# Thirds in the last gated chunk, and both weight units in turn at the mixers' exits, in a two-layer decoder step

## The edit

For the last gated chunk of each ffn (`ups_last`, `convs_last`, and the last lines of GpSimd's `pool_ffn`), the value half's up product is taken third by third, and so are its way through ScalarE, VectorE and GpSimd and the start of the last down product. For this the last group is taken out of the loops of TensorE, ScalarE and VectorE. In `chunk_pair`, the last third takes A0 and A1 in turn. The normed pieces at the mixer's exit have twelve places (`piece`, four rows of three thirds) in place of four; for even k ScalarE shifts a piece in place and GpSimd makes `h_hi` of it by a copy, where before ScalarE wrote `h_hi` and GpSimd did the shift over again. The sample columns' work on VectorE is moved ahead.

```diff
+        def piece(c, k):
+            n = 8 * c + k
+            b = n // 4 % NC
+            return ada_all[:, n % 4, b * CW:(b + 1) * CW]
...
         def chunk_pair(e, ph, i):
...
             for c in range(NC):
                 e.wait_ge(tail_out, 6 * i + 2 * c + 2)
-                for own in ((A0,), (A1,)) if c == 2 else ((A0, A1),):
-                    for kk in range(KD):
-                        if c == 0 and kk == 4:
-                            tail_sum(e, i, 2)
-                        part(c, kk, own)
+                for kk in range(KD):
+                    if c == 0 and kk == 4:
+                        tail_sum(e, i, 2)
+                    part(c, kk)
...
             def hi(c, ks):
...
-                    nc.scalar.activation(h_hi[:, k, chunk(c)], ada_bufs[k % 4][:, chunk(c)], ACT.Identity,
-                                         bias=mod[:, q_shift + k, 0:1]).then_inc(h_hi_done, 1)
+                    dst, done = (h_hi[:, k, chunk(c)], h_hi_done) if k % 2 else (piece(c, k), h_aff)
+                    nc.scalar.activation(dst, piece(c, k), ACT.Identity, bias=mod[:, q_shift + k, 0:1]).then_inc(done, 1)
...
             def pre(c, ks):
                 e.wait_ge(wide_sb, at_sum(i, c))
                 for k in ks:
-                    if k >= 4:
-                        e.wait_ge(h_ready[k % 2], 20 * i + 8 + 4 * c + k // 2 - 1)
+                    if 8 * c + k >= 12:
+                        e.wait_ge(h_ready[k % 2], 20 * i + 8 + (8 * c + k - 12) // 2 + 1)
...
             lo(1, (5, 7))
+            e.wait_ge(wide_sb, at_sum(i, 2))
+            samples(0)
             pre(2, range(4))
-            samples(0)
-            lo(2, (1, 3))
+            lo(2, (1,))
+            samples(1)
             pre(2, range(4, KD))
-            samples(1)
-            lo(2, (5, 7))
+            lo(2, (3, 5, 7))
 
         def pool_tail_lo(e, i, q_shift):
             for c in range(NC):
                 for k in range(0, KD, 2):
-                    buf = ada_bufs[k % 4][:, chunk(c)]
-                    e.wait_ge(h_hi_done, 40 * i + 16 + 8 * c + k + 1)
-                    e.tensor_scalar(buf, buf, mod[:, q_shift + k, 0:1], None, ALU.add).then_inc(lo_pre, 1)
-                    e.wait_ge(lo_pre, 12 * i + 4 * c + k // 2 + 1)
-                    e.tensor_tensor(h_lo[:, k, chunk(c)], buf, h_hi[:, k, chunk(c)].bitcast(F),
+                    e.wait_ge(h_aff, AFF_AT[i] + 4 * c + k // 2 + 1)
+                    e.tensor_copy(h_hi[:, k, chunk(c)], piece(c, k)).then_inc(hi_even, 1)
+                    e.wait_ge(hi_even, 12 * i + 4 * c + k // 2 + 1)
+                    e.tensor_tensor(h_lo[:, k, chunk(c)], piece(c, k), h_hi[:, k, chunk(c)].bitcast(F),
                                     ALU.subtract).then_inc(h_ready[0], 1)
...
         def pool_ffn(e, l):
...
-            z_lo_part(NJ - 1, 1)
+            for c in range(NC):
+                e.wait_ge(ff["zh"], NJ + c)
+                cs = slice(c * CW, (c + 1) * CW if c < 2 else TP)
+                last = e.tensor_tensor(z_lo[1][:, cs], cv[1][:, cs], z_hi[1][:, cs].bitcast(F), ALU.subtract)
...
+                last.then_inc(ff["zl"], 1)
...
+            def ups_last(j, job):                                  # ScalarE; out, z_part: one third each
...
+                out(0)
+                e.wait_ge(ff["conv"][0], j + 1)
+                nc.scalar.activation(cv[0][:, :], cv[0][:, :], ACT.Silu).then_inc(ff["silu"], 1)
+                out(1)
+                e.wait_ge(used[D1], n_split(ph, D1, NG - 1) + 1)
+                z_part(0)
+                out(2)
+                z_part(1)
+                z_part(2)
...
+            def convs_last(j, ch):                                 # VectorE
+                for w in range(2):
+                    for c in range(NC) if w else (None,):
+                        cp, n = (conv_part(c), j + c + 1) if w else (slice(0, UC), j + 1)
+                        e.wait_ge(ff["op1"][w], n)
...
             def down(f, job, last=False):                          # TensorE
...
+                    for c in range(NC):
+                        e.wait_ge(ff["zl"], 2 * f + 2 + c)
+                        for m in range(ahead):
+                            mm = half(m, 1, (c,))
+                            if c == 2:
+                                mm.then_inc(ff["dn"], 1)
...
+            def ups_last(k, job):                                  # TensorE
+                product(e, ph, A0, k, 0, job, h_hi, h_lo)
...
+                for c in range(NC):
+                    for kk in range(KD):
+                        for q, (w, a) in enumerate(((w_hi, h_hi), (w_hi, h_lo), (w_lo, h_hi))):
+                            mm = e.matmul(bank[3 + c][:, 0:CW], w[A1][:, kk * P:(kk + 1) * P], a[:, kk, chunk(c)],
+                                          start=(kk == 0 and q == 0), stop=(kk == KD - 1 and q == 2))
+                    mm.then_inc(last_up if c < 2 else used[A1], 1)
...
-            down(NG - 1, 6 * NG - 4 + jb)
+            with e.Fori(0, (NG - 3) // 2) as i:
+                group(i)
+            group((NG - 3) // 2, last=True)
+            down(NG - 1, 6 * NG - 4 + jb, last=True)
```

More of the change, by code:

```diff
@@ L286, in product_pair @@
                     if q == 0:
-                        e.wait_ge(h_hi_done, H_AT[a_n] + kk + 1)
+                        e.wait_ge(h_hi_done, HI_AT[a_n] + kk + 1)
                     elif q == 2:
@@ L382, in program @@
         dve = sem("dve")
-        lo_pre = sem("h_shifted")
-        H_AT = (0, 8, 40, 48)
+        hi_even = sem("h_hi_even")
+        H_AT, HI_AT, A_AT, AFF_AT = (0, 8, 40, 48), (0, 8, 28, 36), (0, 8, 28, 36), (16, 44)
         SUM_AT, VAL_AT, SQ_AT = (0, 1, 2, 6, 10), (0, 1, 5, 9), (0, 8, 28, 48)
@@ L486, in act_ada @@
                                      scale=gain[:, k, 0:1], bias=mod[:, q_shift + k, 0:1]).then_inc(h_aff, 1)
-                e.wait_ge(h_aff, 8 * a + k + 1)
+                e.wait_ge(h_aff, A_AT[a] + k + 1)
                 e.wait_ge(h_smp, (0, 8, 10, 18)[a] + k + 1)
@@ L492, in split_lo @@
         def split_lo(e, a, k, buf):
-            e.wait_ge(h_hi_done, H_AT[a] + k + 1)
+            e.wait_ge(h_hi_done, HI_AT[a] + k + 1)
             e.tensor_tensor(h_lo[:, k, :], buf[k % len(buf)][:, :], h_hi[:, k, :].bitcast(F), ALU.subtract
@@ L536, in program, with conv_part @@
         copies = sem("copies")
+        last_up, u_last = sem("last_up_parts"), sem("last_up_out")
+        def conv_part(c):
+            return slice(c * CW, (c + 1) * CW if c < 2 else UC)
         ff_load, ff_state = sem("ffn_tables"), sem("ffn_state")
@@ L589, in chunk_pair, with part @@
                 e.wait_ge(split[w_s], n_split(ph, w_s, 0) + 1)
-            def part(c, kk, own):
+            def part(c, kk):
                 for q, (w, a) in enumerate(((w_hi, h_hi), (w_lo, h_hi), (w_hi, h_lo))):
                     if q == 0:
-                        e.wait_ge(h_hi_done, 40 * i + 16 + 8 * c + kk + 1)
+                        e.wait_ge((hi_even, h_hi_done)[kk % 2], (12, 28)[kk % 2] * i + (0, 16)[kk % 2] + 4 * c + kk // 2 + 1)
                     elif q == 2:
                         e.wait_ge(h_ready[kk % 2], 20 * i + 8 + 4 * c + kk // 2 + 1)
-                    for w_s in own:
+                    for w_s in (A0, A1):
                         mm = e.matmul(bank[3 * w_s + c][:, 0:CW], w[w_s][:, kk * P:(kk + 1) * P], a[:, kk, chunk(c)],
@@ L674, in tail_lo @@
         def tail_lo(e, i, q_shift, c, k):
-            e.wait_ge(h_hi_done, 40 * i + 16 + 8 * c + k + 1)
-            e.scalar_tensor_tensor(h_lo[:, k, chunk(c)], ada_bufs[k % 4][:, chunk(c)], mod[:, q_shift + k, 0:1],
+            e.wait_ge(h_hi_done, 28 * i + 16 + 4 * c + k // 2 + 1)
+            e.scalar_tensor_tensor(h_lo[:, k, chunk(c)], piece(c, k), mod[:, q_shift + k, 0:1],
                                    h_hi[:, k, chunk(c)].bitcast(F), ALU.add, ALU.subtract).then_inc(h_ready[k % 2], 1)
@@ L707, in pre @@
                 for k in ks:
-                    if k >= 4:
-                        e.wait_ge(h_ready[k % 2], 20 * i + 8 + 4 * c + k // 2 - 1)
+                    if 8 * c + k >= 12:
+                        e.wait_ge(h_ready[k % 2], 20 * i + 8 + (8 * c + k - 12) // 2 + 1)
                     cs = slice(c * CW, min((c + 1) * CW, TP))
-                    e.scalar_tensor_tensor(ada_bufs[k % 4][:, cs], x[:, k, cs], gain[:, k, 0:1], rstd[:, cs],
+                    e.scalar_tensor_tensor(piece(c, k)[:, 0:cs.stop - cs.start], x[:, k, cs], gain[:, k, 0:1], rstd[:, cs],
                                            ALU.mult, ALU.mult).then_inc(h_pre, 1)
@@ L723, in samples @@
                     ch(e.tensor_tensor(as_seq(tsam), as_seq(tsam), per_seq(gain[:, :, 1:9]), ALU.mult))
[L724 to L727, removed]
+                for par in range(2):
+                    e.wait_ge(h_ready[par], 20 * i + 8 + 4 + 2 * half)
+                lo = (half + 2) * CW - TSAM
```

(117 more changed lines are left out.)

## The computation

```python
def _conv_ffn(h, hist, w_up, cw, cb, w_down):
    u = h @ w_up                                          # 1024 -> 2 x 2816
    full = jnp.concatenate([hist.astype(u.dtype), u], axis=1)
    y = _dwconv(full, cw) + cb
    g, v = jnp.split(y, 2, axis=-1)
    return (jax.nn.silu(g) * v) @ w_down, full[:, -(CONV_F_WIDTH - 1):]

        # in _trunk, for each layer
        x = x + g_m * out                                 # the mixer's result
        h = _rmsnorm(x, p['norm_ffn'][l]) * (1 + sc_f) + sh_f
        out, nh = _conv_ffn(h, hist_f[l], p['f_wup'][l], p['f_cw'][l], p['f_cb'][l], p['f_wdown'][l])
        x = x + g_f * out
```

## Where the time went without the edit

| | |
|---|---|
| profiled execution, its own time | 2634.73 us |
| its span | 2632.9 us |
| TensorE busy | 2474.8 us (94%) |
| VectorE busy | 1272.8 us (48%) |
| ScalarE busy | 945.5 us (36%) |
| GpSimd busy | 963.0 us (37%) |
| mean granted TensorE clock | 0.97 |
| chain that ended last, by engine | PE 81%, DVE 7%, issue 5% |

### Profiler output for the unedited kernel

The page is one execution under the profiler, slowest core; times in us unless marked ns, Lnnn a source line. Parts: engine busy times, 40 slices in busy tenths (PEclk is TensorE's granted clock), DMA queues, the critical chain, the costliest instruction groups (busy, mean ns, idle before and its releaser), DMA issues.

```text
span 2632.9 us, 40178 instructions
## 1 busy us (share of the span) xinstructions
PE 2474.8 (94%) x15995; PEld 2324.3 (88%) x15995; DVE 1272.8 (48%) x1505; ACT 945.5 (36%) x2212; POOL 963.0 (37%) x529
## 2 busy tenths in 40 slices
PE   4899988999999999999899998798999999999996
PEld 2777768989999999999889797688999999999996
DVE  2788885554444443444472214657533343343335
ACT  3311114433434433334363113623433334334344
POOL 1333224464433344344333320145544434334330
PEclk7999999999999999999999999988999999999998
DMA  7467640104444343332311426411111111111101
GB/s 285 153 197 226 201 153 33 56 17 164 164 164 164 134 146 131 124 122 80 110 68 47 154 100 190 159 49 40 65 49 36 38 49 42 48 49 41 49 25 72
DMA packets 91787, 275.98 MB, mean 105 GB/s; under 512 B 27808, under 2 KB 37728, under 8 KB 89824
## 3 DMA queue, kind: packets, MB, share of 16 engines
q1 hardware_dynamic: 91616, 273.42, 30.4%
HBM read 237.25 MB, written 63.00 MB: 114 GB/s over the span
## 4 chain that ended last, share of the span: by engine, by line
PE 81%; DVE 7%; issue 5%; POOL 2%; ACT 2%; DMA 2%; SPq 0%; POOLq 0%; DVEq 0%; ACTq 0%
PE bank L273 51%; PE bank L1823 17%; PE bank L292 2%; PE bank L2049 2%; PE bank L320 1%; POOL w_lo L259 1%; DVE ada_all L711 1%; PE bank L553 1%; PE bank L1851 1%; PE bank L2148 1%; PE bank L415 1%; PE bank L2116 1%; ACT logits L1304 1%; DMA w_raw<-in_ws 1%; PE bank L402 1%
## 5 line engine op out<-in xcount | busy, mean ns | idle before, releaser
L273 PE MATMUL bank<-h_hi,w_hi 128*128 128x352 f32 x2784 | 607.2, 326 | 18.5 <-issue 8.6
L273 PE MATMUL bank<-h_hi,w_lo 128*128 128x352 f32 x2784 | 600.5, 323 | 0.0
L273 PE MATMUL bank<-h_lo,w_hi 128*128 128x352 f32 x2784 | 599.8, 323 | 0.0
L259 POOL TENSOR_TENSOR w_lo<-w_raw,w_hi 128x1024 fp32r<-128x1024 f32 x182 | 487.1, 2678 | 126.7 <-ACT w_hi L1364 113.2
L1464 DVE SCALAR_TENSOR_TENSOR cv<-u,cwb,cv 128x1072 f32<-128x1072 f32 x88 | 150.6, 1712 | 753.5 <-ACT cv L1236 753.5
L273 PEld LDWEIGHTS bank<-h_hi,w_hi 128*128 128x128 f32 x2784 | 473.0, 189 | 45.0 <-issue 31.5
L273 PEld LDWEIGHTS bank<-h_hi,w_lo 128*128 128x128 f32 x2784 | 478.2, 188 | 0.0
L273 PEld LDWEIGHTS bank<-h_lo,w_hi 128*128 128x128 f32 x2784 | 473.2, 188 | 0.0
L255 POOL CAST w_hi<-w_raw 128x1024 fp32r<-128x1024 f32 x168 | 202.4, 1205 | 610.0 <-DMA w_raw<-in_ws 373.8
L510 ACT ACTIVATE tb<-bank,mod 128x352 f32<-128x352 f32 x546 | 258.1, 544 | 236.8 <-PE bank L1823 169.5
L1104 POOL TENSOR_TENSOR z_lo<-cv,z_hi 128x1024 fp32r<-128x1024 f32 x44 | 110.6, 2513 | 472.0 <-ACT z_hi L1254 472.0
(11 more groups left out here) (291 smaller groups left out, 2688.0 us busy)
## 6 DMA issues: line engine op xcount, KB each, us to landing
w_raw<-in_ws SPq DMA_DIRECT2D x182, 512.0 KB, 5.6
w_mod<-in_wm SPq DMA_DIRECT2D x72, 512.0 KB, 6.0
out_kvs<-in_cache SPq DMA_DIRECT2D x8, 4088.0 KB, 20.0
w_modf<-in_wm SPq DMA_DIRECT2D x40, 512.0 KB, 4.1
shifts<-full SPq DMA_DIRECT2D x128, 129.5 KB, 2.5
kb<-in_att SPq DMA_DIRECT2D x18, 512.0 KB, 6.1
w_raw<-in_att SPq DMA_DIRECT2D x18, 512.0 KB, 5.1
x<-in_xt SPq DMA_DIRECT2D x8, 1056.0 KB, 10.4
```

The costliest lines, as they stand in the source:

```text
L259: e.tensor_tensor(w_lo[s][:, :], w_raw[s][:, :], w_hi[s][:, :].bitcast(F), ALU.subtract).then_inc(split[s], 1)
L273: mm = e.matmul(bank[3 * b + c][:, 0:CW], w[s][:, kk * P:(kk + 1) * P], a[:, kk, c * CW:(c + 1) * CW], start=(kk == 0 and q == 0), stop=(k ...
```

## A guess before measuring

The matrix engine, busy 94% of the span, was taken as the bound. 13 us at the loop ends plus 9 at the mixer entries made 22 us, some lost to handovers, giving 2618 us, between 2606 and 2632.

## Measured

The kernel now needs 1.1% less time.

The kernel took 2606.9 us, the median of four runs (2605.23 to 2608.59), against 2636.98 us for the kernel before in the same comparison: a ratio of 0.9887 (95% interval 0.9871 to 0.9903), 30 us less. The profiled execution took 2605.23 us, its span is 2603.4 us (before 2632.9), and the mean granted clock is 0.975 (before 0.97).

The account below looks back on a forecast made before the run.

Parts of the forecast that it names:

- the exits: Entry after each mixer: second unit's matmuls fill gaps and GpSimd's waits shrink; 4.5 us each, 9 us in all.
- the loop ends: End of each ffn loop: the matrix engine's wait for z_lo of the last gated chunk shrinks; 6.5 us each, 13 in all.
- the late pass: Mixer exits: second unit's 30 matmuls after all h arrived, about 7 and 6 us; taken in turn, most fill gaps.
- the chain of the last third: Loop ends: from the up product's bank to z_lo, about 10.5 us with whole passes, put at 5.5 us in thirds.
- the wait left over: Loop ends: the matrix engine's wait for z_lo, about 7.65 us each before, shrinks to under 1 us.
- the loss to the next bank: Loop ends: against the gain, the next down product finds its bank about 1 us later.
- shorter waits for GpSimd's h_lo: Mixer exits: these waits, 7.1 us, shrink as GpSimd's addition becomes a plain copy and buffers are no longer awaited.
- The extra hop through GpSimd: Rival: h_hi's extra hop and smaller pieces delay h and z, unrolled group awaits instructions; about 2645 us, slower at 0.04.

## Afterwards

### Why the prediction was right, and where a term was too small

The forecast was 2618 us between 2606 and 2632, faster; the kernel took 2606.9 us, 30 us less than the kernel before. The main cause is that two kinds of standstill of the matrix engine went away, in about equal parts: by the traces of before and after, the exits of the two mixers are 7.5 and 7.7 us shorter and the ends of the two loops 7.6 and 8.0 us (of the 7.7, about 1.3 is a clock that happened to be lower before). The forecast had 9 us for the exits and 13 for the loop ends. So the direction and both places were right, but the gain was forecast at about 20 us, and the time lies only 0.9 us above the lower end of the range: both terms were too small, that of the exits above all.

**The loop ends: right, a little low.** The forecast put the chain of the last third at 5.5 us, the wait left over at under 1 us, and the loss to the next bank at 1 us. The trace shows 5.5 us, no wait at the first end and 0.8 us at the second, and for the bank 1.4 us at the first end and 1.1 at the second. With the last chunk taken whole again, and all else as changed, the wait of 7.5 us came back and the two ends took 7.0 and 7.6 us longer. The missing part is the clock: behind the old wait the granted clock was 0.93 on average over 24 us, between its two levels of 1.2 and 2.4 GHz, and 7% of 24 us is 1.7 us; in the profile after the change it is 1.00. The Trainium skill, in "TensorE: Matmul & The Clock Gate", section "What's actually happening", says that the throttled clock is the default and activity releases it. The trace agrees in so far as 7.4 us of idle time stood ahead of the lower clock. But the clock does not always stay up where that idle time is gone: with the thirds and only a part of the new exits (the order of the two units, or the twelve places and GpSimd's copy), it fell at the second end all the same, and that end gained 6.5 us, the forecast's own figure, in place of 8.0.

**The exits: direction right, the step on the late pass wrong.** The forecast put 4.5 us on each exit. It named first the second unit's pass over the last third, most of whose matmuls were to fill the gaps, and only then shorter waits for GpSimd's h_lo. With the thirds kept and only the order of the two units changed, exit and following products got 1.4 and 2.1 us shorter. With the twelve places and GpSimd's copy, and the order as before, they got 5.4 and 6.0 us shorter; with both 7.0 and 6.2. The larger part was when h arrived. From the timeline of the kernel before, its last piece:

```profile
537.35 1.01 DVE L711 SCALAR_TENSOR_TENSOR ada_all<-x,gain,rstd 128x320 f32<-128x320 f32 x2 [0.85 <-POOL h_lo L770]
...
543.01 0.93 POOL L770 TENSOR_TENSOR h_lo<-ada_all,h_hi 128x352 fp32r<-128x352 f32 x1
```

and from the timeline of the kernel after:

```profile
535.00 3.15 DVE L685 SCALAR_TENSOR_TENSOR h_lo<-ada_all,mod,h_hi 128x352 fp32r<-128x352 f32 x3
...
536.66 1.10 POOL L779 TENSOR_TENSOR h_lo<-ada_all,h_hi 128x352 fp32r<-128x352 f32 x1
```

Before, VectorE waited for GpSimd to hand a buffer back, and the last h_lo was there at 543.94, 57.35 us into the exit. After, it is there at 538.15, 52.80 us into an exit that begins 1.24 us earlier. That is 4.55 of the 7.5 us. The other 2.9 us is what follows the arrival: 6.96 us before, most of it the second unit's pass at a granted clock of 0.66, and 4.02 us after, of which 1.4 us is a new wait for ScalarE to empty a bank.

**The extra hop through GpSimd, the feared loss, cost nothing that the traces show.** GpSimd became faster instead. The groups of the kernel before, by line and form:

```profile
L768 POOL TENSOR_SCALAR ada_all<-ada_all,mod 128x352 f32<-128x352 f32 x24 | 33.0, 1373 | 49.0 <-ACT h_hi L647 49.0
...
L770 POOL TENSOR_TENSOR h_lo<-ada_all,h_hi 128x352 fp32r<-128x352 f32 x24 | 23.1, 964 | 2.0
```

and of the kernel after:

```profile
L779 POOL TENSOR_TENSOR h_lo<-ada_all,h_hi 128x352 fp32r<-128x352 f32 x24 | 26.0, 1085 | 1.9
...
L777 POOL CAST h_hi<-ada_all 128x352 fp32r<-128x352 f32 x24 | 16.3, 678 | 51.7 <-ACT ada_all L657 51.7
```

An even piece takes 1.76 us of GpSimd in place of 2.34. With the shift put back alone, exit and following products took 2.8 and 2.9 us longer: 1.3 us in the exit, at whose end the engine waited 1.9 us for the next weights, which GpSimd splits behind its last h_lo, and 1.5 us behind it, where the granted clock was 0.85.

**What the forecast left out.** The stretches between exit and loop end, with one loop turn less in each layer, got 0.9 and 1.2 us shorter; but in the runs of single parts, which have one turn less too, they were from 1.6 us shorter to 1.2 us longer, so it is not shown that the turn gave this. About 1.3 us of the second exit's gain was a lower clock in the one execution of the kernel before that was profiled. Against these, the stretch from the first loop's end to the attention's output product was 3.4 us longer (403.35 to 406.73 us). Of this, 3.2 us lie in one piece of the attention, here from the windows of the kernel before:

```profile
1670.47:1689.33 18.86, 16.99 (x234) 13.91 (x235) 11.78 (x52) 9.41 (x37) 0.00 (x0) 1.00 0.42 147
```

and of the kernel after:

```profile
1654.35:1676.41 22.06, 20.13 (x235) 16.55 (x235) 11.76 (x52) 9.41 (x37) 0.00 (x0) 0.85 0.43 156
```

The same matmuls ran at a granted clock of 0.85 in place of 1.00. What else got longer or shorter in the stretch, by up to 1.5 us, nearly cancels; a store that the attention waits for took 4.41 us before and 7.60 after, but from the last product ahead of it to the next scores only 0.6 us more passed. The piece took 22.1 to 22.3 us at 0.85 in every run of parts of the change too, that without the thirds among them. Whether the change lowers the clock there, or the one profiled execution of the kernel before was an exception, is open.

### What to carry to other kernels

Before reordering matmuls around a gap, look at when the last operand lands and who holds its buffers: here an earlier arrival was worth 5.4 and 6.0 us and the better order alone 1.4 and 2.1. An engine that finishes a side task sooner may pay by what is queued behind it, as GpSimd's weight split showed. When a standstill of the matrix engine is cut, look at the clock behind it too: here 1.7 us were lost behind a wait of 7.4 us. But count on that gain only as a chance, as the clock fell at the second loop's end in two of the five profiles with thirds.

### What the runs showed of the hardware

On GpSimd, adding a value per partition to one 128 x 352 tile took 1.373 us, longer than subtracting two such tiles (0.964 us before the change, 1.085 us after), and a cast copy took half of it (0.678 us). The Trainium skill's "GPSIMD Engine Reference", section "4.1 Engine selection", calls one-input operations roughly line-rate and two-input ones about twice as slow as on VectorE. The subtraction agrees: VectorE's sum of two tiles of that size took 0.575 us in the kernel before, by line and form:

```profile
L685 DVE TENSOR_TENSOR x<-x,tb 128x352 f32<-128x352 f32 x12 | 6.8, 575 | 8.3 <-ACT tb L621 8.1
```

For the copy no run has VectorE's time beside it. The shift, one tensor and a scalar column, took twice the copy's time, and so does not go with it.

The same busy time of 8.68 us held 58 matmuls at a granted clock of 1.00 and 49 at 0.83, in the same place of the same code in two executions. So two profiles can differ by over 1 us at an exit without any difference in the program.
